# Five small reorderings between VectorE, GpSimd and TensorE in a three-layer network

**Profile.** The page is one execution under the profiler, slowest core; times in us unless marked ns, Lnnn a source line. Parts: engine busy times, 40 slices in busy tenths (PEclk is TensorE's granted clock), DMA queues, the critical chain, the costliest instruction groups (busy, mean ns, idle before and its releaser), DMA issues. The chain is left out here.

```text
span 3949.4 us, 60563 instructions
## 1 busy us (share of the span) xinstructions
PE 3744.2 (95%) x22834; PEld 2627.1 (67%) x22834; DVE 2719.7 (69%) x5077; ACT 1408.9 (36%) x3129; POOL 947.5 (24%) x574
## 2 busy tenths in 40 slices
PE   8999999999899999998899999998899999999877
PEld 5565565566566666665888888887666666666544
DVE  5666566565677777775477777765466788788884
ACT  1232232222111111112344444443344656565553
POOL 0354354444244333332122222212000000000000
PEclk9999999999999999999999999999999999999998
DMA  7433433333656665634966666642543432323100
GB/s 253 152 124 135 149 126 133 138 130 132 203 162 176 171 167 167 187 119 144 304 197 193 195 201 203 192 156 92 170 134 126 139 115 76 122 82 99 51 3 30
DMA packets 482053, 577.42 MB, mean 146 GB/s; under 512 B 129445, under 2 KB 386282, under 8 KB 479594
## 3 DMA queue, kind: packets, MB, share of 16 engines
q1 hardware_dynamic: 481770, 573.54, 44.8%
HBM read 510.32 MB, written 63.15 MB: 145 GB/s over the span
## 5 line engine op out<-in xcount | busy, mean ns | idle before, releaser
L451 PE MATMUL e_ps<-arena 128*128 128x386 f32 (+1 forms) x1960 | 654.1, 487 | 5.9 <-DVE arena L501 2.9
L451 PEld LDWEIGHTS e_ps<-arena 128*128 128x128 f32 x1960 | 364.8, 191 | 250.7 <-issue 19.3
L451 PE MATMUL o_ps<-arena 128*128 128x320 f32 x1624 | 462.9, 436 | 16.4 <-PEq L67 3.9
L451 PEld LDWEIGHTS o_ps<-arena 128*128 128x128 f32 x1624 | 301.3, 191 | 147.0 <-issue 18.2
L3164 PE MATMUL s_ps<-s_w_out,s_catT 128*128 128x512 f32 x512 | 242.5, 611 | 0.0
L843 PE MATMUL e_ps<-e_w_out,e_gt 128*128 128x512 f32 x512 | 223.9, 595 | 0.0
L1415 PE MATMUL o_ps<-o_w_out,o_gt 128*128 128x512 f32 x512 | 222.3, 592 | 0.0
L188 PE MATMUL d_ps<-arena 128*128 128x128 f32 x1600 | 208.9, 281 | 4.2 <-DMA arena<-w_in 1.7
L3626 DVE SCALAR_TENSOR_TENSOR s_acc<-s_Lg,arena,s_acc 128x512 f32<-128x512 f32 (+3 forms) x266 | 167.9, 680 | 55.3 <-ACT s_Lg L3407 51.2
L3407 ACT ACTIVATE s_Lg<-s_ps 128x512 f32<-128x512 f32 (+3 forms) x304 | 145.7, 547 | 164.5 <-PE s_ps L3274 146.7
L188 PEld LDWEIGHTS d_ps<-arena 128*128 128x128 f32 x1600 | 188.4, 191 | 11.4 <-issue 3.4
(11 more groups left out here) (611 smaller groups left out, 7558.5 us busy)
## 6 DMA issues: line engine op xcount, KB each, us to landing
arena<-l_w_in SPq DMA_DIRECT2D x48, 1024.0 KB, 7.8
arena<-weight_sums SPq DMA_DIRECT2D x64, 768.0 KB, 5.9
arena<-later_sums SPq DMA_DIRECT2D x92, 512.0 KB, 4.5
arena<-w_in SPq DMA_DIRECT2D x48, 768.0 KB, 5.3
arena<-w_in SPq DMA_DIRECT2D x70, 512.0 KB, 4.3
arena<-l_w_in SPq DMA_DIRECT2D x32, 1040.0 KB, 8.2
xb<-x SPq DMA_DIRECT2D x64, 512.0 KB, 7.8
arena<-l_w_in SPq DMA_DIRECT2D x16, 1544.0 KB, 9.0
```

Source lines behind the costliest of these rows:

```text
L451: m = pe.matmul(bank[(g + k) % 2][:, 0:self.n], rows[:, kk * P:(kk + 1) * P], cols[:, kk, :], start=(kk == 0 and k in (0, 1, 4)), stop=(kk ...
```

**Old kernel.**

| what | value |
|---|---|
| time, median of 3 runs | 3949.42 us (3942.54 to 3949.57) |
| the profiled execution's own time | 3951.13 us |
| its span | 3949.4 us |
| TensorE matmuls, busy | 3744.2 us, 95% |
| VectorE busy | 2719.7 us, 69% |
| ScalarE busy | 1408.9 us, 36% |
| GpSimd busy | 947.5 us, 24% |
| mean granted TensorE clock | 0.985 |

**Task.**

```python
# even layer: spatial gating, then the gate g_b
o_b = _spatial_gating(gelu(u), gelu(sv), sgu_ln_g, sgu_ln_b, w_s, b_s) * silu(g_b)
x1 = _layer_norm(DN_ALPHA * x + concatenate([o_a, o_b]) @ w_out, ln_g, ln_b)

# odd layer: retention in chunks; w_inter is "winter", dmat the decay inside a chunk
scores = einsum('bnihd,bnjhd->bnhij', q, k) * dmat
o_intra = einsum('bnhij,bnjhe->bnihe', scores, v)
o_inter = einsum('bnihd,hi,bnhde->bnihe', q, w_inter, s_in)

# sparse attention of the last layer, by blocks of 128 queries
rel = einsum('bqhd,bsd->bqhs', iqb, ik)
score = einsum('bqh,bqhs->bqs', iwb, relu(rel))
_, sel = lax.top_k(where(causal, score, -inf), 256)
logits = einsum('bqhr,bqkr->bqhk', qb, kv_sel) * (R_KV ** -0.5) + bias
o = einsum('bqhk,bqkr->bqhr', softmax(logits), kv_sel)
o = einsum('blhr,hrd->blhd', o, w_uv) * silu(z)

# end of the last layer
mix = concatenate([o_a, o_b]) @ w_out
x = x + gate * rmsnorm(mix, g_post)
```

**Patch.** It has five parts. In the last block of the even layer VectorE does the affine part of the spatial gating and the gating by g_b that GpSimd did. In the odd layer the product for qw moves from behind the copies of q and k to just ahead of the masking of the scores. In the sparse layer TensorE waits for the rows of the block before (mix_ready) behind the leading logits, which exist in the last block alone. In the sparse layer one sum of the projections moves from behind the search share of the fourth head to ahead of it. GpSimd's gating of z waits for the first head's maximum of its block.

```diff
--- before.py
+++ after.py
@@ -1007,6 +1007,11 @@
                     dve.tensor_scalar(usv[u][:, 512 + g * P:512 + (g + 1) * P], usv[u][:, 512 + g * P:512 + (g + 1) * P], mv[:, g, 0:1],
                                       rs2[:, g:g + 1], ALU.subtract, ALU.mult)\
                        .then_inc(*(norm_ready if g == 3 else o).inc())
+                if b.last:
+                    dve.wait_ge(*norm_ready.upto(i))
+                    dve.tensor_tensor(usv[u][:, 512:1024], usv[u][:, 512:1024], sgu_grow[:], ALU.mult).then_inc(*o.inc())
+                    o.settle()
+                    dve.tensor_tensor(usv[u][:, 512:1024], usv[u][:, 512:1024], sgu_brow[:], ALU.add).then_inc(*sn_ready.inc())
                 two.sum_weights(dve, *at2, 3)
 
                 dve.wait_ge(*o_made.upto(i))
@@ -1031,7 +1036,10 @@
                     dve.scalar_tensor_tensor(cat[:, 512 + g * P:512 + (g + 1) * P], Up[:, g * P:(g + 1) * P], bsT[:, g:g + 1],
                                              usv[u][:, g * P:(g + 1) * P], ALU.add, ALU.mult)\
                        .then_inc(*(ob_ready if g == 3 else o).inc())
-                if not b.last:
+                if b.last:
+                    dve.wait_ge(*ob_ready.upto(i))
+                    dve.tensor_tensor(cat[:, 512:1024], cat[:, 512:1024], gb[u], ALU.mult).then_inc(*cb_ready.inc())
+                else:
                     for k in range(3):
                         two.combine(dve, bank, *at2, k + 2)
                         three.sum_weights(dve, *at3, k)
@@ -1088,13 +1096,13 @@
                 pool.tensor_tensor(gates[u], gates[u], gt[:], ALU.mult).then_inc(*o.inc())
                 o.settle()
                 pool.tensor_tensor(ga[u], ga[u], gla_row[:], ALU.mult).then_inc(*gate_ready.inc())
-                pool.wait_ge(*norm_ready.upto(i))
-                pool.tensor_tensor(usv[u][:, 512:1024], usv[u][:, 512:1024], sgu_grow[:], ALU.mult).then_inc(*o.inc())
-                o.settle()
-                pool.tensor_tensor(usv[u][:, 512:1024], usv[u][:, 512:1024], sgu_brow[:], ALU.add).then_inc(*sn_ready.inc())
-                pool.wait_ge(*ob_ready.upto(i))
-                pool.tensor_tensor(cat[:, 512:1024], cat[:, 512:1024], gb[u], ALU.mult).then_inc(*cb_ready.inc())
                 if not b.last:
+                    pool.wait_ge(*norm_ready.upto(i))
+                    pool.tensor_tensor(usv[u][:, 512:1024], usv[u][:, 512:1024], sgu_grow[:], ALU.mult).then_inc(*o.inc())
+                    o.settle()
+                    pool.tensor_tensor(usv[u][:, 512:1024], usv[u][:, 512:1024], sgu_brow[:], ALU.add).then_inc(*sn_ready.inc())
+                    pool.wait_ge(*ob_ready.upto(i))
+                    pool.tensor_tensor(cat[:, 512:1024], cat[:, 512:1024], gb[u], ALU.mult).then_inc(*cb_ready.inc())
                     pool.wait_ge(*lnn_ready.upto(i))
                     pool.tensor_tensor(cat[:], cat[:], ln_grow, ALU.mult).then_inc(*o.inc())
                     o.settle()
@@ -1566,10 +1574,11 @@
                     dve.tensor_copy(qz[a:a + 64].rearrange("p (g b) t -> p b g t", b=2)[:, a // 64],
                                     frm[a:a + 64, 0:256].rearrange("p (g t) -> p g t", g=2)).then_inc(*o.inc())
                 dve.tensor_copy(kT[:], frm[:, 256:512].rearrange("p (g t) -> p g t", g=2)).then_inc(*qk_ready.inc())
+
+            def mask_scores(i, frm):
+                dve.wait_ge(*qk_ready.upto(i))
                 o.settle()
                 dve.tensor_tensor(qw[:], qz[:], winter[:], ALU.mult).then_inc(*o.inc())
-
-            def mask_scores(i, frm):
                 dve.wait_ge(*sc_made.upto(i))
                 dve.tensor_tensor(probs[:], frm[:].rearrange("p (h t) -> p h t", h=4), dmat[:], ALU.mult)\
                    .then_inc(*probs_ready.inc())
@@ -3214,17 +3223,13 @@
                     logits(0, c)
                 for h in range(4):
 
-                    if h == 0:
-                        project(i, "h0")
-                        if i and i != HELD + 1:
-
-                            pe.wait_ge(*mix_ready.upto(i - 1))
-                    else:
-                        project(i, f"h{h}")
-
+                    project(i, f"h{h}")
                     lead = min(3, n_pieces) if i >= BLOCKS - 1 else 0
                     for c in range(lead):
                         logits(h + 1, c)
+                    if h == 0 and i and i != HELD + 1:
+
+                        pe.wait_ge(*mix_ready.upto(i - 1))
                     if i == HELD + 1:
                         own.wait_group(pe, own.group(BLOCKS // 2 - 1, 2))
                         mix(i - 1, 4 * h, 4 * h + 4, 0)
@@ -3567,14 +3572,15 @@
                         dve.tensor_tensor(acc[:, j * P:(j + 1) * P], acc[:, j * P:(j + 1) * P], late[:], ALU.add).then_inc(*o.inc())
                     if i and i != HELD + 1 and h == 0:
                         mix_rows(i - 1)
+                    if groups and h == 3:
+                        own.combine(dve, bank, *((groups[0], 4) if even else (groups[2], 0)))
                     if searched:
                         if h == 0:
                             start_search(j)
                         search(j, h)
                     if h == 3:
                         normalise_ckv(i + 2)
-                    sums = ([(0, 0)], [(0, 1)], [(0, 2), (0, 3)], [(0, 4)]) if even else \
-                        ([(1, 1)], [(1, 2), (1, 3)], [(1, 4)], [(2, 0)])
+                    sums = ([(0, 0)], [(0, 1)], [(0, 2), (0, 3)], []) if even else ([(1, 1)], [(1, 2), (1, 3)], [(1, 4)], [])
                     for g, n in sums[h] if groups else []:
                         own.combine(dve, bank, groups[g], n)
                 if searched:
@@ -3653,6 +3659,7 @@
 
             def gate(i):
                 pool.wait_ge(*zsig_ready.upto(i))
+                pool.wait_ge(*mx_ready.upto(i, 1))
                 pool.tensor_tensor(z[:, i % 4, :], z[:, i % 4, :], sgz[:], ALU.mult).then_inc(*gz_ready.inc())
 
             gate(0)
```

**Estimate beforehand.** TensorE is busy 95% of the span, so time ends where it waits or VectorE's top-k search sets the order. Terms 6 + 1 + 3 + 3 + 1 + 1 = 15 us give 3934 us; predicted 3935 us, range 3925 to 3946.

**After the run.** Faster: a run takes 0.59% less time than it did.

The kernel after takes 3921.11 us, the median of 5 runs (3920.12 to 3930.36), against 3949.42 us before (3942.54 to 3950.95). The ratio is 0.9941, with a 95% interval of 0.9927 to 0.9956: faster by 23 us, 17 to 29. The ratio is a better guide than the two medians, because executions of one kernel differ by up to 10 us and more with the granted clock of TensorE.

The account below looks back on a forecast made before the run.

Parts of the forecast that it names:

- The odd layer was put at 3 us: Odd layer: qw's product no longer ahead of the third sum, for which TensorE waited 3.5 and 2.7 us; 3 us won.
- The sparse sum was put at 7 us: Sparse layer: with the sum ahead of VectorE's search both TensorE waits go; 6 us kept in odd blocks, 1 in even.
- odd blocks would keep 6 us: Sparse layer, seven odd blocks: of a 7.3 us wait about 6 us kept, since VectorE's next product is ready.
- even blocks would give back all but 1 us: Sparse layer, six even blocks: 1 of 6.3 us kept, as VectorE's product ends about when TensorE now asks for it.
- 3 us for the leading logits: Sparse layer's last block: about 3 us of a 6.0 us wait come back; the transposes behind still need the output rows.
- 1 us for the gating: Critical end: VectorE's bias addition took 1.53 us beside GpSimd's gating of z, against 0.42 us; 1.1 us leaves, counted as 1.
- The gating in the middle blocks was put at nothing: A few middle blocks of the sparse layer have the same bias-addition delay beside GpSimd's gating; nothing counted for them.
- The even layer's last block was put at 1 us: Even layer's last block: VectorE is quicker than GpSimd with the gate, behind a 1.7 us wait; about 1 us won.
- The strongest way to slower: Sparse layer: gating delays VectorE's causal mask 1.1 us in 14 blocks, 15 us lost, about 3958 us; slower overall given 0.05.

**Why the prediction had the direction right and the size too small.**

**The main cause.** The kernel became 23 us faster (ratio 0.9941, 0.9927 to 0.9956), and about half of that comes from one product of VectorE in the odd layer, which no longer stands ahead of a sum that TensorE needs. With that move alone the kernel before became 11 us faster (ratio 0.9972, 0.9960 to 0.9985), with that product one instruction lower alone 9.5 us (0.9976), and the changed kernel with that move undone kept 14 us (0.9964). All seven of TensorE's waits for this sum are gone, and they cost 1.11 or 1.17 us each: 8.0 us.

**The odd layer was put at 3 us; it gave 11.** This is the step that failed, a term of the right mechanism that was mis-sized. The prediction counted 6.2 us of tabulated waits for the third sum and took half of it. Two rows show what it missed. The product for qw takes 1.77 us in seven blocks and 0.68 us in eight others: in those seven it begins while GpSimd works on a 2.34 us product of its own, and it ends 0.55 us behind that. So its removal frees far more of VectorE's queue than the 0.9 us of wait. All of the wait had to go, not half of it. And the waits understate what they cost: a row of 0.91 us idle delays the next work by 1.17 us (5.58 us against 4.41 us between the same two points). 8.0 us follow from this. The remaining 3 us are smaller pieces, among them the waits for the second sum, which fell from 3.2 to 2.3 us. The traces of the changed kernel put 12.9 us into this layer, those with this move alone 9.4 us, about 11 us at the same clock. Most of the difference is a wait in the first block, 3.1 us before, 2.5 us with this move alone and 0.9 us in the changed kernel. In the changed kernel the lower clock fell at another moment of that block (between 1050 and 1054 us the granted clock is 0.57, against 1.00 before), so this piece may be the clock's; no run settles it.

The product waits for GpSimd's operation to end. In the seven blocks before it began about 1.2 us ahead of that end, in seven blocks with the product one instruction lower about 0.8 us ahead of it, and in all fourteen it ended 0.54 to 0.55 us behind it. The Trainium skill, SBUF — State Buffer, section "SBUF: two separate sides", says why: VectorE and GpSimd have a shared port pair, "an exclusive lock, not a bandwidth split", which a VectorE operation with two SBUF inputs needs beside a GpSimd operation that reads SBUF, and the one that begins second waits for the whole instruction. The trace agrees: 1.77 us in place of 0.68 us beside GpSimd, and no delay for the sum with an operand in PSUM (0.47 us). By the Trainium skill, Perfetto Trace Analysis, section "Tensor Engine Instruction (MATMUL, LD_WEIGHTS)", the end of a matmul in the profile is an estimate. That fits an idle time that reads too short, here by 0.26 us for one wait, but no run shows that it is the reason.

**The sparse sum was put at 7 us; it gave 5.5 us, 2 to 9.5.** Right within its interval. The claim was that odd blocks would keep 6 us, because VectorE's product of the head results is ready there, and that even blocks would give back all but 1 us. The even blocks did so: with the sum moved alone they gained 7.3 us and gave back 6.5 us to the wait for the head results. The odd blocks kept 3.6 us. The head results are ready there, but the next sum, which VectorE also makes behind the search, is not, and they gave back 4.9 of 8.5 us to it; the prediction had no term for that. In both kinds of block the gain, 5.5 us, came up to 3275 us, where the search passes are short, and nothing came behind. There TensorE's freed time turned into new waits on the same VectorE: in the changed kernel 12.8 us for the head results in place of 6.8, and 4.6 us for the following sum in place of 0.2.

**The last block was put at 3 us for the leading logits and 1 us for the gating.** The last 80 us of the changed kernel are 4.2 us shorter, of which 3.4 us less at the lower clock make 1.7 us. At the same granted clock (0.93) that stretch took 77.24 us with neither part, 75.36 us with the leading logits and 74.74 us with both: 1.9 us and 0.6 us. The wait of 6.0 us became one of 3.2 us, for the exponentials, so the mechanism was right and both sizes too large. By time neither is told from nothing: the leading logits alone gave 1.2 us with an interval from 5.5 us won to 2.8 us lost (0.9986 to 1.0007), and undoing the gating alone moved the ratio by 0.0001.

**The gating in the middle blocks was put at nothing; it gave about 2.4 us.** The prediction saw that a few middle blocks have the same hold-up and counted none of them. There are three: two masks and one addition of the bias take 1.0 to 1.4 us in place of 0.28 and 0.43 us, and between the same matmuls TensorE took 1.0 us, 0.3 to 0.8 us and 0.9 us less with the gating behind the maximum. That is an estimate from single traces. With 11 us for the odd layer, 5.5 us for the sum, 1.9 us for the leading logits and 3 us for the gating, nearly all of the 23 us have a place.

**The even layer's last block was put at 1 us.** It gave 0.7 us in the traces. No run measures it alone, and with unchanged code the layer's length varied by more, so the size is not shown; the rows are. VectorE's two operations take 0.69 us each, but TensorE then waits 5.3 us for VectorE's state update, against 5.7 us for GpSimd before, since the new work stands ahead of that update; the gain is in the later gate, 1.7 us of wait become 0.65 us.

**The strongest way to slower did not happen.** It had VectorE's causal mask held up 1.1 us in each of 14 blocks by the gating that now begins with it. The fourteen took 281 to 283 ns each, while in the kernel before two of them took more than 1 us. VectorE's short operation goes first, as the prediction argued: the gating begins 0.23 us behind it in nine blocks and 0.7 us and more behind it in five.

**The range.** The median of 3921.11 us lies 4 us below the range of 3925 to 3946 us; the time before and the ratio give 3926 us, just inside it. That the total came so near is in part luck, since errors cancelled: the odd layer's term was short by 8 us and the gating's by 2 us, while those for the sparse sum and the leading logits were too large by 2.6 us together. Executions of one kernel scatter by the granted clock: in the two traces 7.1 us of a 31.4 us difference lie in unchanged work that ran at a granted clock of 0.83 before and 0.95 after.

**What to carry to other kernels.**

When TensorE waits for a short operation of VectorE, look at what stands ahead of it in VectorE's queue and at its own duration in just those blocks: a duration that doubles beside a running GpSimd operation points to the cause, and the cure can be the order in the queue, since the held-up operation may stay slow where nobody waits for it. Move what TensorE needs ahead of what it doesn't; moving a sum ahead of a search paid only while the search was not itself what the next wait ended on. Count a short wait of TensorE at more than its tabulated idle time, here 1.17 us for 0.91 us.

**What was not expected of the hardware.**

A product of two SBUF operands on VectorE (128x512, 0.68 us by itself) took 1.77 us beside GpSimd, in seven blocks within 7 ns, and 1.38 us when begun 0.4 us later in GpSimd's operation. It ended 0.54 to 0.55 us behind that operation each time: the delay is the rest of GpSimd's running operation.

The same work between 2740 and 2810 us took 70 us at a granted clock of 0.83 and 63 us at 0.95. A change of 5 us can't be read from single traces of this kernel without that number beside it, while stretches between the same matmuls at the same granted clock repeat closely (from 3120 to 3150 us 30.14 to 30.16 us in six kernels with the old gating, 29.14 and 29.16 us in two with the new); an experiment that changed nothing in the odd layer found it 4.0 us longer, with 6.8 us more of it at the lower of the two levels.
